# A decoder step on one core: the first layer's delta heads and memory heads taken in turn, its head sums gathered in one bank, and the opening reordered

### What is the reference?

```python
mn = mf * rsqrt(mean(mf*mf) + EPS)                  # 256 memory tokens
kv = einsum('bmd,ld,lde->lbme', mn, g_mem, w_mem_kv)   # keys and values of the memory, both layers
h = rmsnorm(x, g_mix[0]); proj = h @ w_in           # q, k, v, z, gates b and a, memory queries mq
beta = sigmoid(b); g = -exp(a_log) * softplus(a + dt_bias)
o, s_new = gated_delta_rule(q, k, v, g, beta, s_prev)  # prompt: chunks of 128; samples: one step each
o = rmsnorm(o, g_onorm) * silu(z)                   # over the 128 values of a head
s = einsum('bqhd,bkhd->bhqk', mq, mk) * 64**-0.5; p = softmax(s)   # memory heads
o_mem = einsum('bhqk,bkhd->bqhd', p, mv)            # samples: their own cached keys and values
x = x + concatenate([o, o_mem], -1) @ w_out[0]
```

### Which lines change?

*Opening.* The scaling of the memory transposes goes half to ScalarE (tiles 4 to 7). The page numbers are computed by VectorE behind convolution block 9, and the page table, the masks, the router weights and three gains are loaded by SP behind block a2; a new semaphore `late_in` counts the last four. The stream's squared sums move behind the second `kv` block. The gates are computed the other way round: 32 weight columns are stationary, `hT` moves, in four column groups of the array whose partial sums are transposed behind block a0 and added by VectorE.

*Delta stage.* A turn i takes delta head i and memory head i, and two sample rows. The states have six buffers in place of two. For the norm, all six heads are squared ahead; a one-hot column as stationary puts a head's sum into row h of one bank (6 x 512); one root and one reciprocal of 6 x 512 follow; a selecting matrix broadcasts a row back to 128 partitions, which VectorE multiplies with. The sample columns of the norm are done apart at the end. The cached keys of all 8 samples have buffers of their own (in `qkv`, no longer needed) and are loaded with the states.

```diff
 # SP
             weights([("kv", 0, i) for i in range(4)])
-            load(lmw.bitcast(I32), a["const_masks"], masks_in)
-            load(wba, rows(a["w_in_a"][0])[:, :, CONV + H * HD:CONV + H * HD + SEL], small_in)
-            load(wrt, rows(a["w_router"][0]), small_in)
...
+            load(wba, rows(a["w_in_a"][0])[:, :, CONV + H * HD:CONV + H * HD + 32], small_in)
             load(alog, a["a_log"].partition_broadcast(P).rearrange("p l h -> p (l h)"), small_in)
             load(dtb, a["dt_bias"].partition_broadcast(P).rearrange("p l h -> p (l h)"), small_in)
-
+            weights([("kv", 1, i) for i in range(4)])
+            weights([("a", i) for i in range(3)])
+            load(lmw.bitcast(I32), a["const_masks"], masks_in)
+            load(wrt, rows(a["w_router"][0]), late_in)
...
             for j in range(GP):
                 sp.dma_start(page_rows[j * P // GP:(j + 1) * P // GP, :],
...
-            weights([("kv", 1, i) for i in range(4)])
-            weights([("a", i) for i in range(QKV + H + 2)])
+            weights([("a", i) for i in range(3, QKV + H + 2)])
...
+            delta_load(0)
+            delta_load(1)
+            for n in range(NB):
+                memory_row(0, n, False)
+            for h in range(2, H):
+                delta_load(h)
+                if h % 2:
+                    for n in range(4 * (h // 2 - 1), 4 * (h // 2)):
+                        memory_row(0, n, True)
...
-            sp.wait_ge(on_done, H)
             for i in range(2):
                 sp.wait_ge(sd_out[i], 16 * H // 2)
-            memory_rows(0)
             filled(sp, ("mos", 0))
 # TensorE
             for l in range(2):
-                pe.wait_ge(mnT_ready, KT * (l + 1))
+                pe.wait_ge(mnT_ready, 2 * KT)
                 for blk in range(4):
                     weights_block(pe, ("kv", l, blk), mnT[:, l], [(0, MEM)])
+                    if (l, blk) == (0, 1):
+                        stream_sum(NORM_MIX0, KT)
...
-            stream_sum(NORM_MIX0, KT)
             pe.wait_ge(h_ready, KT)
-            pe.wait_ge(small_in, 112)
-            b = claim(pe, "ba")
-            for t in range(NT + 1):
...
+            pe.wait_ge(small_in, 48)
+            gates = [claim(pe, ("ba4", hf)) for hf in range(2)]
+            for k in range(2):
+                for hf, (lo, hi) in enumerate(HALVES):
+                    for j in range(QUADS):
+                        mm = pe.matmul(gates[hf][32 * j:32 * j + 32, 0:HALF], wba[:, 2 * j + k, :], hT[:, 2 * j + k, lo:hi],
+                                       start=(k == 0), stop=(k == 1), skip_group_check=True)
...
+            def head_sums():
+
+                b = claim(pe, "osum")
+                for h in range(H):
+                    pe.wait_ge(on_sq, h + 1)
+                    mm = pe.matmul(b[0:H, :], one_of[:, H - 1 - h:2 * H - 1 - h], on_square(h), start=(h == 0), stop=(h == H - 1))
+                mm.then_inc(full("osum"), 1)
+
+            def head_roots(h):
+
+                pe.wait_ge(on_root, 1)
+                b = claim(pe, ("ob", h))
+                pe.matmul(b, sel[0:H, h, :], rows6[:, 0:S], start=True, stop=True).then_inc(full(("ob", h)), 1)
...
+            memory_queries(0)
+            memory_scores(0, 0)
+            for i in range(H):
+                delta_read(i)
+                if i + 1 < MH:
+                    memory_scores(0, i + 1)
+                delta_turn(i)
+                if i < MH:
+                    memory_row(0, 2 * i)
+                    memory_row(0, 2 * i + 1)
+                delta_write(i)
+                if i < MH:
+                    memory_head(0, i)
+                if i == 1:
+                    head_sums()
+                if 2 <= i < 5:
+                    head_roots(2 * (i - 2))
+                    head_roots(2 * (i - 2) + 1)
+                if i == 4:
+                    memory_row_scores(0)
+            memory_row_weights(0)
+            sample_norm()
+            memory_row_values(0)
 # VectorE
-            for l in range(2):
-                for kt in range(KT):
-                    b = filled(dve, ("memT", kt // 2))
+            for kt in range(KT // 2):
+                b = filled(dve, ("memT", kt // 2))
+                for l in range(2):
                     dve.tensor_scalar(mnT[:, l, kt, :], b[:, (kt % 2) * MEM:(kt % 2 + 1) * MEM],
...
-            dve.wait_ge(table_in, 16 * GP)
-            dve.tensor_copy(page_f, page_rows).then_inc(page_rows_ready, 1)
...
+                if blk == 9:
+                    page_numbers()
...
+            memory_max(0, 0)
+            for i in range(H):
+                delta_values(i)
+                if i + 1 < MH:
+                    memory_max(0, i + 1)
+                if i < MH:
+                    memory_norm(0, i)
+                    memory_row(0, 2 * i)
+                    memory_row(0, 2 * i + 1)
+                delta_state(i)
+                if i == 1:
+                    freed(dve, "osum")
+                    dve.reciprocal(rows6[:, 0:S], rows6[:, 0:S]).then_inc(on_root, 1)
+                if 2 <= i < 5:
+                    head_norm(2 * (i - 2))
+                    head_norm(2 * (i - 2) + 1)
+                if i == 4:
+                    memory_row_max(0)
+            memory_row_norm(0)
 # ScalarE
+            for kt in range(KT // 2, KT):
+                b = filled(act, ("memT", kt // 2))
+                for l in range(2):
+                    act.activation(mnT[:, l, kt, :], b[:, (kt % 2) * MEM:(kt % 2 + 1) * MEM], ACT.Copy,
+                                   scale=gains[:, kt, GAIN_MEM + l:GAIN_MEM + l + 1]).then_inc(mnT_ready, 1)
...
+            memory_queries(0)
+            memory_exps(0, 0)
+            for h in range(H):
+                act.activation(on_square(h), hT[:, h, 0:S], ACT.Square).then_inc(on_sq, 1)
+            for i in range(H):
+                b = filled(act, ("vnt", i))
+                act.activation(vnt[0:NB, :], b[0:NB, 0:P], ACT.Copy).then_inc(free(("vnt", i)), 1)
+                if i + 1 < MH:
+                    memory_exps(0, i + 1)
+                if i < MH:
+                    memory_head(0, i)
+                if i == 1:
+                    b = filled(act, "osum")
+                    act.activation(rows6[:, 0:S], b[0:H, :], ACT.Sqrt, bias=epst[0:H, 0:1], scale=1.0 / HD)\
+                       .then_inc(free("osum"), 1)
+                if i == 4:
+                    memory_row_exps(0)
 # GpSimd
             freed(pool, ("skt", 1))
+            pool.wait_ge(pd_out, 16 * H)
             for h in range(H):
                 if h:
                     filled(pool, ("outer", h - 1, 1))
```

More of the change, by code:

```diff
@@ new lines, in delta_write, with memory_scores @@
+            def delta_write(h):
+                freed(pe, ("vnt", h))
+                pe.wait_ge(kmask_ready, h + 1)
+                for half in range(2):
+                    b = claim(pe, ("outer", h, half))
+                    for j in range(4):
+                        n = 4 * half + j
+                        mm = pe.matmul(b[:, j * P:(j + 1) * P], kmask[0:NB, n, :], vnt[0:NB, :], start=True, stop=True)
+                    mm.then_inc(full(("outer", h, half)), 1)
+            def memory_scores(l, m):
+                r = slice((m % 2) * MD, (m % 2) * MD + MD)
+                for j in range(2):
+                    b = claim(pe, ("ms", l, m, j))
+                    for i in range(2):
+                        t = 2 * j + i
+                        mm = pe.matmul(b[:, i * MEM:(i + 1) * MEM], mqs[l][r, m // 2, t * P:(t + 1) * P],
+                                       memkT[r, l, m // 2, :], start=True, stop=True)
+                    mm.then_inc(full(("ms", l, m, j)), 1)
@@ new lines, in memory_queries, with memory_row @@
+            def memory_queries(l):
+                b = claim(pe, ("mqs", l))
+                for j in range(2):
+                    mm = pe.transpose(b[0:NB, j * P:(j + 1) * P], mqs[l][:, j, S:T], ident)
+                mm.then_inc(full(("mqs", l)), 1)
+            def memory_row(l, n):
+                freed(pe, ("mqs", l))
+                b = claim(pe, ("mqb", l, n))
+                pe.matmul(b[:, 0:MEM], sel[0:NB, n, :], mqst[0:NB, :], start=True, stop=True).then_inc(full(("mqb", l, n)), 1)
@@ new lines, in memory_row_scores, with memory_row_weights @@
+            def memory_row_scores(l):
+                pe.wait_ge(kb_used, NB * (l + 1))
+                b = claim(pe, ("mst", l))
+                for t in range(2):
+                    mm = pe.transpose(b[0:NB * MH, t * P:(t + 1) * P], msc[:, t, :], ident)
+                mm.then_inc(full(("mst", l)), 1)
+            def memory_row_weights(l):
+                pe.wait_ge(m32_norm, l + 1)
+                b = claim(pe, ("msp", l))
+                for t in range(2):
+                    mm = pe.transpose(b[:, t * 32:(t + 1) * 32], Pm32[0:32, t * P:(t + 1) * P], ident[0:32, 0:32])
+                mm.then_inc(full(("msp", l)), 1)
```

(34 more changed lines are left out.)

391 lines of the change are left out of this document (191 added, 200 removed).

### What did one profiled run look like?

One profiled execution on the slowest core, in us unless ns is written; L12 is line 12 of the kernel. 1 busy time (PEld: TensorE's weight loads), 2 busy tenths in 40 slices (PEclk: granted clock), 3 DMA queues, 4 the chain that ended last, 5 costly groups with the idle time before them and its releaser, 6 DMA issues.

```text
span 2462.5 us, 35495 instructions
## 1 busy us (share of the span) xinstructions
PE 2175.0 (88%) x14790; PEld 1958.0 (80%) x14790; DVE 713.7 (29%) x1351; ACT 515.7 (21%) x1099; POOL 244.3 (10%) x325
## 2 busy tenths in 40 slices
PE   4899998976789999999888699897799999999991
PEld 4788787874579999997644566686799999999991
DVE  2245466537232222222334344302000000000003
ACT  1233422203122212211134133202010111011101
POOL 0100011020003303300300123100000000000001
PEclk8899999965699999999998599987899999999996
DMA  7222100031213242342520356500987997899773
GB/s 190 79 69 69 44 2 5 1 86 37 74 46 95 74 116 86 82 116 64 163 104 18 137 184 241 160 9 36 258 214 207 222 262 209 199 243 245 207 197 122
DMA packets 452949, 306.12 MB, mean 124 GB/s; under 512 B 22381, under 2 KB 435456, under 8 KB 448704
## 3 DMA queue, kind: packets, MB, share of 16 engines
q1 hardware_dynamic: 433812, 225.76, 35.1%
q0 software_dynamic: 19024, 78.72, 9.5%
HBM read 276.44 MB, written 28.14 MB: 124 GB/s over the span
## 4 chain that ended last, share of the span: by engine, by line
PE 84%; DVE 8%; DMA 3%; issue 2%; ACT 1%; SPq 1%; POOL 1%; POOLq 0%; DVEq 0%; ACTq 0%
PE bank L1217 17%; PE bank L530 16%; PE bank L1246 9%; PE bank L878 5%; PE bank L880 5%; PE bank L882 5%; PE bank L1058 3%; PE bank L727 2%; PE bank L712 1%; PE bank L722 1%; PE bank L1072 1%; PE bank L1099 1%; PE bank L867 1%; SPq L2353 1%; DVE arena L1488 1%
## 5 line engine op out<-in xcount | busy, mean ns | idle before, releaser
L1217 PE MATMUL bank<-arena,w_ring 128*128 128x176 f32 x2816 | 423.6, 314 | 6.1 <-issue 6.1
L1217 PEld LDWEIGHTS bank<-arena,w_ring 128*128 128x128 f32 x2816 | 422.7, 191 | 6.9 <-issue 6.7
L530 PE MATMUL bank<-hT,w_ring 128*128 128x260 f32 x1440 | 326.5, 389 | 6.6 <-DVE hT L1278 5.5
L530 PEld LDWEIGHTS bank<-hT,w_ring 128*128 128x128 f32 x1440 | 278.3, 194 | 51.0 <-issue 6.7
L1820 ACT ACTIVATE arena<-bank 128x512 f32<-128x512 f32 (+5 forms) x284 | 135.7, 494 | 498.1 <-PE bank L530 212.8
L1246 PE MATMUL bank<-arena 128*128 128x176 f32 x1408 | 219.8, 313 | 0.0
L1246 PEld LDWEIGHTS bank<-arena 128*128 128x128 f32 x1408 | 210.2, 190 | 0.0
L1782 DVE TENSOR_TENSOR arena<-arena,bank 128x176 f32<-128x176 f32 x88 | 29.7, 337 | 432.2 <-PE bank L1217 432.2
L878 PE MATMUL bank<-hH,gu_high 128*128 128x260 f32 x704 | 143.4, 285 | 8.6 <-DVE hL L1269 8.6
L880 PE MATMUL bank<-hL,gu_high 128*128 128x260 f32 x704 | 142.4, 284 | 0.0
L882 PE MATMUL bank<-hH,w_low 128*128 128x260 f32 x704 | 142.1, 283 | 0.0
(11 more groups left out here) (446 smaller groups left out, 2897.0 us busy)
## 6 DMA issues: line engine op xcount, KB each, us to landing
w_ring<-in_we_gate SPq DMA_DIRECT2D x88, 512.0 KB, 7.1
w_ring<-in_we_up SPq DMA_DIRECT2D x88, 512.0 KB, 7.3
arena<-in_we_down SPq DMA_DIRECT2D x64, 704.0 KB, 6.5
w_ring<-in_w_in_a SPq DMA_DIRECT2D x26, 512.0 KB, 3.8
w_ring<-in_w_gate SPq DMA_DIRECT2D x22, 512.0 KB, 3.9
w_ring<-in_w_up SPq DMA_DIRECT2D x22, 512.0 KB, 3.7
arena<-in_w_down SPq DMA_DIRECT2D x16, 704.0 KB, 6.7
slots<-arena POOLq DMA_DIRECT2D x4, 2560.0 KB
```

The costliest lines, as they stand in the source:

```text
L530: mm = pe.matmul(out[i][:, 0:hi - lo], w_ring[:, s, kt, :], rhs[:, kt, lo:hi], start=(kt == 0), stop=(kt == KT - 1))
L1217: mm = pe.matmul(bank[bk][:, 0:SLOTS], w_ring[:, s, kt, :], hTe[:, kt, :], start=(kt == 0), stop=(kt == KT - 1))
```

### How fast was the old version?

| | |
|---|---|
| median of 3 runs | 2464.22 us (2459.19 to 2464.44) |
| the profiled execution, its own time | 2464.23 us |
| its span in the profile | 2462.5 us |
| TensorE busy, share of the span | 88% |
| VectorE, ScalarE, GpSimd | 29%, 21%, 10% |
| mean granted clock of TensorE | 0.911 |
| bytes moved | 306 MB |

### What did the forecast say?

TensorE, the chain that ended last for 84% of the span, was taken to bound the kernel, so only its idle time or instructions pay. 2464.2 - 43.6 (opening) - 33.8 (delta stage) = 2387 us, range 2354 to 2414.

### What happened to the run time?

Run time went down by 3.2%.

The changed kernel takes 2382.68 us (median of 4 runs, 2379.07 to 2388.35); the kernel before took 2462.83 us beside it (4 runs, 2459.19 to 2464.44). The ratio is 0.968, with a 95% interval of 0.967 to 0.969: 80 us less. The forecast was 2387 us, in a range of 2354 to 2414. The profiled execution took 2382.39 us, its span 2380.4.

The account below looks back on a forecast made before the run.

Parts of the forecast that it names:

- Opening, 43.6 us forecast: Opening: page table wait and norm wait gone, gates cheaper; first a-block 42.6 us earlier, 1.6 more gained, less 0.64.
- Both waits: Opening, TensorE: 17.4 us for the copy of `convw` and 9.16 us for the normed `hT` were to go.
- the 1.6 less 0.64: First three a-blocks: 1.6 us gained by coming from dense work, less 0.64 us for five transposes after block 0.
- the transposes of `xT`, 32 at 0.13 us: Opening, TensorE: with eight sample transposes (1 us) they end at 24.6 us, where the first kv block begins.
- the upper bound: Opening: first kv block at 28 us at the latest, if TensorE had to wait for all eight VectorE evictions (26 + 1 = 27).
- Delta stage, 33.8 us forecast: Delta, norm and memory stage: heads interleaved in turns, six reciprocals become one; gain 33.8 us, at least 22.
- 22.1 and 11.5: Delta stage: about 22 us gained at the low clock throughout, plus 11.5 us where turns 1 and 3 run high.
- The waits that were costed at nothing: Page numbers, SP's late loads, POOL's mask: nothing; uncovered, SP at most 14.7 us, mask 1.9, ScalarE's extra table loads 2.6.
- The loop didn't warm by itself (2356): Rival, delta stage: the loop runs at the high clock and VectorE's 57 us bound it, gain 65 us; chance 0.12.
- "36" (2406): Rival: kv weights or squares come late, opening gains only 36 us, loop at the low clock gains 22; chance 0.12.
- 2430: Rival, opening: the page table wasn't the blocker, something behind it is as long, opening gives nothing; chance 0.06.
- 2480: Rival, delta stage: queue order serialises the turns, stage 59 us later, less the opening's 43.6; chance 0.06.

Follow-up runs that it names:

- the opening alone: The kernel before with every edit of the opening and none of the delta stage: 2419.36 us, ratio to the kernel before 0.982.
- the page numbers in front: The changed kernel with VectorE's page numbers ahead of the copies of convw and xT again, and SP's late loads ahead of kv layer 1: 2401.08 us.
- the further transposes: The changed kernel with 14 more TensorE transposes of the identity, read by nobody, between the gains and the memory transposes: 2385.12 us.

### Why the prediction held, step by step

**Opening, 43.6 us forecast, 41.0 by the trace.** Both waits went, to the places named. The terms behind the first kv block fit: from it to the first a-block 35.4 us were forecast and 35.3 measured. From there to the first state read 407.25 us became 406.2, as the 1.6 less 0.64 had it, but the other profiles have 406.3 to 409.7, so that this 1 us isn't shown. What is missing lies in one term, 2.8 us late at the first kv block: **the transposes of `xT`, 32 at 0.13 us**. That price came from a row of 12 of them; in the profile after, the same instructions took 0.20 us each. VectorE, whose copies I had as the upper bound, isn't the cause: it waited 0.16 us for TensorE ahead of most of them. In these two profiles the record of the granted clock doesn't tell the two paces apart. Stretches of the kernel before and of the one after (columns as above; an instruction counts in each stretch that it touches):

```profile
19.50:21.20 1.70, 1.57 (x14) 1.29 (x12) 1.70 (x6) 0.00 (x0) 0.00 (x0) 1.00 1.07 267
```

```profile
20.40:22.00 1.60, 1.60 (x9) 1.60 (x9) 1.15 (x2) 0.00 (x0) 0.00 (x0) 1.00 1.00 264
```

14 instructions in 1.57 us there, 9 in 1.60 here, both with 1.00. In three other profiles it does: in those of the opening alone, of the page numbers in front and of the further transposes. Two stretches of the last, out of one unbroken row of the transposes (20.02 to 25.40 us):

```profile
20.00:21.00 1.00, 1.00 (x11) 0.98 (x10) 0.87 (x2) 0.00 (x0) 0.00 (x0) 1.00 1.15 335
22.00:23.00 1.00, 1.00 (x7) 1.00 (x6) 0.93 (x3) 0.00 (x0) 0.00 (x0) 0.50 1.10 284
```

So the slow pace is that of the low clock, and the profile after has it with 1.00 beside it (6 or 7 instructions in each microsecond from 21 to 26 us): there the record is hardly the level at which they ran, though that profile alone doesn't show it. The Trainium skill (TensorE: Matmul & The Clock Gate, part 1) says that the number of slow matmuls at a start differs from run to run, and that clock records have been seen to be unreliable; the spread of 3.71 to 6.53 us agrees with the first, the 1.00 beside the slow pace with the second. The forecast should have carried the slow pace, 32 x 0.25 = 8 us (1.97 for 8), as the other end of this term; its 24.6 us lies within the 23.6 to 27.5 of the seven profiles, so that the miss is this execution's as much as the term's.

**Delta stage, 33.8 us forecast, 36.3 by the trace.** The forecast's own terms, 22.1 and 11.5, make 33.6, a stage of 114.9 us. The 11.5 us that the prediction took off for the clock fall on turn 1 (6.2), turn 2 (2.6) and turn 3 (2.7):

| | forecast | measured |
|---|---|---|
| turn 0 | 14.9 | 14.7 |
| turn 1 | 29.4 - 6.2 = 23.2 | 22.9 |
| turn 2 | 18.4 - 2.6 = 15.8 | 16.0 |
| turn 3 | 19.4 - 2.7 = 16.7 | 17.5 |
| turn 4 | 12.9 | 11.1 |
| turn 5 | 8.8 | 8.6 |
| tail, row values, copy | 22.6 | 21.6 |
| sum | 114.9 | 112.3 |

The clock rose where it was expected, at the value product and the head sums of turn 1 (5.32 us, the bound of 5.2 at the high clock) and at the end of turn 3, and beyond that only over the read of turn 4. Three terms were off, and partly cancel. Two sample rows cost 2.07 us and not 1.44: the price was a mean over a row that had begun at the high clock; four times 0.63 is 2.5 us too little. Neighbouring pieces overlap by 0.1 to 0.2 us, which a sum of durations leaves out. And the read of turn 4 ran near the high clock, 2.13 us instead of 3.58. The waits that were costed at nothing cost nothing: VectorE's list has no wait for the cached keys, and ScalarE's table loads (1.28 us each, three in the stage) lie beside TensorE's work, but for the last, whose root and reciprocal are in the tail.

The reason given for the low clock, few columns or few rows, was half tested: widening the rows alone, with zeros, raised the clock and took 11 and then 6 us more off. The Trainium skill's rule that the clock rises with sustained activity of TensorE (the same page) is not what this stage shows, as far as the profile's busy time tells activity: in turn 0 it was busy 14.67 of 14.70 us at 0.50.

**Behind the stage,** 4.9 us went that no step explains. The stretch from the output product to the end took 1797.1 to 1804.1 us in the eleven profiles, 1799.2 and 1802.9 in the two of the changed kernel: a spread of 7 us, and before's profile is its upper end. With one profile of the kernel before, that this is chance is likely and not shown. The nearness of 2387 to 2382.68 is in part luck: the opening fell 2.6 us short, the stage gave 2.5 more, and these 4.9 came on top.

**The rivals.** The loop didn't warm by itself (2356), but it can be made to in part: 2365 us with the rows filled, at a mean granted clock of 0.81 over the six turns (0.58 in the changed kernel). The opening fell short by less than "36" (2406), the table was the blocker (2430 is out by the 15.7 us row), and the turns didn't serialise (2480 is out by waits of 0.8 us).

### What carries over to other kernels?

Order each engine's queue by who waits: one early wait for a late transfer (a table that only layer 1 needs) stopped three engines, and the idle time cost a fifth more again through TensorE's clock. Where several short chains through all engines are to be run, give each engine their pieces in turns; it brought 27 us here, the early loads of the cached keys, by the rows, some 6, and the merging of six reciprocals into one only some 4. And if a stage shows a TensorE that is busy at 0.50, try its operands with few partitions at 128 with zeros: it cost two fills and one load here and gave 17 us.

### What did the hardware show that was not expected?

- Contractions over 8 or 6 partitions, widened to 128 with zeros in the stationary operand at least, raised the mean granted clock over the six turns from 0.58 to 0.70 (writes) and 0.81 (rows and roots as well). Which of the operands counts, and how many rows it takes, was not tried.
- Sixteen matmuls of two columns ran at the high clock in the midst of such work (1.84 us, against 3.4 to 3.6), while 64 of them in a row, 13.8 us without a pause, stayed at 0.50 in every kernel.
- In the first 27 us, transposes of one shape went at 0.12 to 0.23 us each in one execution and the next, and changed pace in the midst of unbroken work. Three profiles record the change as one of the granted clock between 1.00 and 0.50; the others record 1.00 beside both paces.
